# A two-layer hybrid decoder trunk: the first two column blocks computed side by side, rope steps spaced by ticks, reciprocals applied one tile at a time

**Profile.** The page is one execution under the profiler, slowest core; times in us unless marked ns, Lnnn a source line. Parts: engine busy times, 40 slices in busy tenths (PEclk is TensorE's granted clock), DMA queues, the critical chain, the costliest instruction groups (busy, mean ns, idle before and its releaser), DMA issues.

```text
span 1569.3 us, 26190 instructions
## 1 busy us (share of the span) xinstructions
PE 1541.7 (98%) x10404; PEld 1420.8 (91%) x10404; DVE 944.9 (60%) x1827; ACT 669.9 (43%) x1324; POOL 172.8 (11%) x312
## 2 busy tenths in 40 slices
PE   6999999999999999999999999999999999999999
PEld 6999899999999999999998889888999878888887
DVE  7677587677778544334335776876787774532221
ACT  7777566623322423223236775666232342321211
POOL 0000665400000000000000006643000000000000
PEclk9999999999999999999999999999999999999999
DMA  6222111123212223334332222112232122234442
GB/s 264 85 83 104 57 55 55 55 83 110 82 55 81 81 81 118 127 124 156 128 128 106 81 81 81 55 58 78 82 108 67 69 81 84 105 114 156 132 151 68
DMA packets 38297, 151.77 MB, mean 97 GB/s; under 512 B 5264, under 2 KB 13984, under 8 KB 22944
## 3 DMA queue, kind: packets, MB, share of 16 engines
q1 hardware_dynamic: 38176, 150.10, 28.3%
HBM read 141.22 MB, written 8.59 MB: 95 GB/s over the span
## 4 chain that ended last, share of the span: by engine, by line
PE 89%; DVE 7%; issue 2%; POOL 1%; ACT 0%; DMA 0%; SPq 0%; DVEq 0%; POOLq 0%
PE ps_gemm L980 77%; PE ps_mix L891 2%; PE ps_mix L810 2%; PE ps_mix L856 2%; PE ps_mix L824 1%; PE ps_gemm L785 1%; DVE w_lo L1047 1%; DVE h_att L1376 1%; DVE h_qp L1339 1%; DVE h_k L1347 1%; DVE rstd L1065 1%; PE ps_mix L852 1%; PE ps_mix L934 1%; PE ps_mix L949 1%; PE ps_mix L951 0%
## 5 line engine op out<-in xcount | busy, mean ns | idle before, releaser
L980 PE MATMUL ps_gemm<-x_hi,w_hi 128*128 128x264 f32 (+1 forms) x2240 | 557.7, 314 | 13.4 <-DVE w_lo L1047 10.3
L980 PE MATMUL ps_gemm<-x_hi,w_lo 128*128 128x264 f32 (+1 forms) x2240 | 542.2, 307 | 0.0
L980 PE MATMUL ps_gemm<-x_lo,w_hi 128*128 128x264 f32 (+1 forms) x2240 | 541.7, 307 | 0.0
L980 PEld LDWEIGHTS ps_gemm<-x_hi,w_hi 128*128 128x128 f32 x2240 | 364.4, 189 | 34.7 <-DVE w_lo L1047 10.7
L980 PEld LDWEIGHTS ps_gemm<-x_hi,w_lo 128*128 128x128 f32 x2240 | 362.7, 189 | 19.5
L980 PEld LDWEIGHTS ps_gemm<-x_lo,w_hi 128*128 128x128 f32 x2240 | 362.3, 189 | 16.9
L570 ACT ACTIVATE w_hi<-w_stage 128x512 fp32r<-128x512 f32 x464 | 266.3, 619 | 161.4 <-DVE z L1127 122.7
L1047 DVE TENSOR_TENSOR w_lo<-w_stage,w_hi 128x512 fp32r<-128x512 f32 x392 | 255.2, 688 | 70.1 <-ACT w_hi L570 65.1
L980 PE MATMUL ps_gemm<-mixed_hi,w_lo 128*128 128x264 f32 (+1 forms) x768 | 205.2, 322 | 0.0
L980 PE MATMUL ps_gemm<-mixed_lo,w_hi 128*128 128x264 f32 (+1 forms) x768 | 205.0, 321 | 0.0
L980 PE MATMUL ps_gemm<-mixed_hi,w_hi 128*128 128x264 f32 (+1 forms) x768 | 203.9, 320 | 0.0
(11 more groups left out here) (180 smaller groups left out, 1517.3 us busy)
## 6 DMA issues: line engine op xcount, KB each, us to landing
w_stage<-in_w_in SPq DMA_DIRECT2D x83, 1024.0 KB, 4.9
w_stage<-in_w_out SPq DMA_DIRECT2D x32, 1024.0 KB, 5.3
x_in<-in_xT SPq DMA_DIRECT2D x4, 1056.0 KB, 10.1
res<-in_xT SPq DMA_DIRECT2D x16, 264.0 KB, 5.4
h1T<-z SPq DMA_DIRECT2D x16, 264.0 KB, 5.8
res<-h1T SPq DMA_DIRECT2D x16, 264.0 KB, 5.3
a_rden<-rden SPq DMA_DIRECT2D x32, 128.0 KB, 4.8
out<-z SPq DMA_DIRECT2D x16, 256.0 KB, 5.6
```

The costliest lines, as they stand in the source:

```text
L980: ins = pe.matmul(g[:, bank, 0:size], ws, xs[:, k, c:c + size], start=tick == 0 and i == 0, stop=tick == TICKS - 1 and i == 2)
```

**Old kernel.**

- time, median of 3: 1571.52 us (1570.84 to 1571.66)
- the profiled execution: 1571.08 us
- its span in the trace: 1569.3 us
- TensorE matmul busy: 1541.7 us, 98%
- VectorE busy: 944.9 us, 60%
- ScalarE busy: 669.9 us, 43%
- GpSimd busy: 172.8 us, 11%

**Task.**

```python
def rms_norm(x, g):
    x32 = x.astype(jnp.float32)
    y = x32 * lax.rsqrt(jnp.mean(x32 * x32, axis=-1, keepdims=True) + RMS_EPS)
    return (y * g.astype(jnp.float32)).astype(x.dtype)

def hybrid_layer(h, norm_g, w_in, lb, q_norm_g, k_norm_g, sinks, hgrn_norm_g,
                 pool_w, pool_scale, w_out, pos, valid):
    xn = rms_norm(h, norm_g)
    proj = xn @ w_in                       # 2048 -> 5376 columns, 528 tokens
    qa, fa, ia, ga, qb, kb, vb, gb, uc, gc = jnp.split(proj, splits, axis=-1)
    oa = hgrn2_mixer(qa, fa, ia, lb, valid)                     # gated recurrence, 4 heads
    ya = rms_norm(oa, hgrn_norm_g)
    qh = rope(rms_norm(qb, q_norm_g), pos)                      # 16 query heads of 64
    kh = rope(rms_norm(kb, k_norm_g), pos)                      # 2 key heads of 64
    yb = swa_sink_attention(qh, kh, vb, sinks)                  # window 128, division by the denominator
    yc = multiscale_pool(uc, valid, pool_w, pool_scale)
    mixed = jnp.concatenate([ya * silu(ga), yb * silu(gb), yc * silu(gc)], axis=-1)
    return h + mixed @ w_out
```

**Change tried.** The first two column blocks (v and k of layer 0) are computed together: for each of the 16 row pieces of x, TensorE does six matmuls for block 0 and, except at four of them, six for block 1; block 1's last four follow at the end. x comes in six pieces, the first two of one row piece each, and the weights of both blocks in thirds between them, two of these pieces on ScalarE's queue. Two matmuls on zeros go ahead. In this stretch only 4 of the 16 squares of x are taken; the other 12 are taken in block 2, one at each tick. ScalarE copies the raw sums of both blocks out of PSUM, and VectorE multiplies them by 1/rms later, in block 3, tick 6; 1/rms itself is started at block 3, tick 4 (before: block 1, tick 11). Blocks 2 to 5 of layer 0 are taken out at ticks of their own. The nine rope steps of layer 0 now stand 13 ticks apart, from block 3, tick 8 on; in layer 1 they stay 16 apart. In both layers the matmul for the norm of a rope step writes to another PSUM tile than before, and the two swaps of 32 partitions that ScalarE did are done by GpSimd. Small preparations (lower bounds, masks) are spread over blocks 2 to 10. The reciprocal denominators of attention, which multiplied four tiles in a row at tick 6 of blocks 23 and 25, multiply one tile each at ticks 4, 8, 10 and 14.

```diff
@@ -55,10 +55,42 @@
 
 
 def mini_tick(n):
-    return {"rms": RMS_TICK, "pool": POOL_TICK}.get(MINI[n][0], MINI_TICK)
-
-
-EARLY_SQUARES = 8
+    return POOL_TICK if MINI[n][0] == "pool" else MINI_TICK
+
+
+def slot_minis(n):
+    return n in MINI and MINI[n][0] in ("pool", "hnorm")
+
+
+RMS_AT = (3 * TICKS + 4, 1 * TICKS + 11)
+ROPE_AT = ([3 * TICKS + 8 + 13 * r for r in range(9)], [TICKS * (2 + r) for r in range(9)])
+ROPE_MINI, ROPE_LAST = (5, 8), (13, 17)
+LATE_OUT = {0: 3 * TICKS + 6, 1: 3 * TICKS + 6, 2: 58, 3: 71, 4: 84, 5: 96}, {0: 1 * TICKS + 12}
+V_AT = (3 * TICKS + 8, 2 * TICKS + 1)
+
+
+def rope_at(layer, n, tick, after):
+
+    at = TICKS * n + tick - after
+    return ROPE_AT[layer].index(at) if at in ROPE_AT[layer] else None
+
+
+def chunks_out(N, tick):
+
+    layer, n = divmod(N, len(IN_CHUNKS) + KC)
+    if tick == 0 and N and not (n and n - 1 in LATE_OUT[layer]):
+        yield N - 1
+    for c in LATE_OUT[layer]:
+        if LATE_OUT[layer][c] == TICKS * n + tick:
+            yield N - n + c
+
+
+X_PIECES = ((0, 1), (1, 2), (2, 4), (4, 8), (8, 12), (12, 16))
+EARLY_SQUARES = {3: 0, 6: 1, 9: 2, 12: 3}
+N_EARLY = len(EARLY_SQUARES)
+SECOND_SKIPS = (3, 7, 11, 15)
+WARM_MATMULS = 2
+SECOND_HI = {1: (2, 2), 4: (2, 3), 6: (3, 0), 8: (3, 1), 10: (3, 2), 12: (3, 3)}
 ROPE_CHUNKS = list(range(1, 10))
 NROPE = len(ROPE_CHUNKS)
 TANH_CHUNKS = [n for n, (kind, _) in enumerate(IN_CHUNKS) if kind in ("gate", "hq")]
@@ -87,7 +119,7 @@
 ATT_Q0 = [0, len(ATT_B[0])]
 
 
-RECIP_LOAD_SLOTS, RECIP_SLOTS, RECIP_TICK = (22, 24), (23, 25), 6
+RECIP_LOAD_SLOTS, RECIP_SLOTS, RECIP_TICKS = (22, 24), (23, 25), (4, 8, 10, 14)
 
 
...
@@ -414,32 +450,40 @@
                             meta = all_[j, kv, i, 0, 0:N_META].unsqueeze(0).broadcast_to([64, N_META])
                             sp.dma_start(rdb[rows, i, 0:N_META], meta).then_inc(s_rdi, 16)
 
-            def load_x(q):
-                sp.dma_start(xin[:, 4 * q:4 * q + 4], xT[:, 4 * q:4 * q + 4]).then_inc(s_x[q], 16)
-
-            sp.dma_start(prm_sb[:], prm).then_inc(s_prm0, 16)
+            def load_x(i):
+                ks = slice(*X_PIECES[i])
+                sp.dma_start(xin[:, ks], xT[:, ks]).then_inc(s_x[i], 16)
+
+            def load_first_w(c, k0, k1, done):
+                sp.dma_start(wst[:, c, k0:k1].rearrange("p k c -> p (k c)"), w_in[0, c, :, k0 * P:k1 * P])\
+                  .then_inc(done, 16)
+
             load_x(0)
-            sp.dma_start(wst[:, 0, 0:4].rearrange("p k c -> p (k c)"), w_in[0, 0, :, 0:4 * P]).then_inc(s_wfirst, 16)
+            load_first_w(0, 0, 4, s_wq[0][0])
             load_x(1)
-            sp.dma_start(wst[:, 0, 4:].rearrange("p k c -> p (k c)"), w_in[0, 0, :, 4 * P:]).then_inc(s_w[0], 16)
             load_x(2)
+            load_first_w(0, 4, 8, s_wq[0][1])
             load_x(3)
-            load_w(1)
-            sp.dma_start(pw_sb[:].rearrange("p l g c -> p l (g c)"), pool_w).then_inc(s_prm, 16)
-            sp.dma_start(cst[:], c_f32).then_inc(s_prm, 16)
-            sp.dma_start(cst2[:], c_mask).then_inc(s_prm, 16)
+            load_first_w(0, 8, 16, s_w[0])
+            load_first_w(1, 8, 16, s_w[1])
+            load_x(4)
+            load_x(5)
             for N in range(NTOT):
                 layer, n = divmod(N, NC)
                 if N + 2 < NTOT:
                     load_w(N + 2)
-                if n == 0:
+                if N == 0:
+                    sp.dma_start(pw_sb[:].rearrange("p l g c -> p l (g c)"), pool_w).then_inc(s_prm, 16)
+                    sp.dma_start(cst[:], c_f32).then_inc(s_prm, 16)
+                    sp.dma_start(cst2[:], c_mask).then_inc(s_prm, 16)
+                if n == (0 if layer else 2):
 
                     sp.wait_ge(s_xlo, 16)
...
@@ -540,9 +584,25 @@
                 pool.tensor_tensor(den[0:nq, 4 * q:4 * q + 4], st_den[0:nq, Q % 4], st_es[0:nq, Q % 4], ALU.add)\
                     .then_inc(s_ads, 1)
 
+            def rope_swap(layer, n):
+
+                R = NROPE * layer + ROPE_CHUNKS.index(n)
+                zi = (NC * layer + n) % 2
+                c0, w = span(layer, n)
+                pool.wait_ge(s_z, NC * layer + n + 1)
+                if R:
+                    pool.wait_ge(s_ropeo, R)
+                for quarter in range(2):
+                    a, b = 32 * quarter, 32 * (quarter ^ 1)
+                    pool.tensor_copy(tb[a:a + 32, PAD + c0:PAD + c0 + 2 * w],
+                                     z[b:b + 32, zi, PAD + c0:PAD + c0 + 2 * w]).then_inc(s_swap, 1)
+
             for N in range(NTOT):
                 layer, n = divmod(N, NC)
                 for tick in range(TICKS):
+                    r = rope_at(layer, n, tick, 0)
+                    if r is not None:
+                        rope_swap(layer, r + 1)
                     if 1 <= tick <= 4 and n and CHUNKS[n - 1][0] == "u":
                         pooling(N - 1, tick - 1)
                     at = att_at(layer, n, tick, EXP_LAG)
...
@@ -581,19 +641,31 @@
                     act.wait_ge(s_ss, 16 * layer + k - 1)
                 act.activation((ta_, tb_)[k % 2], src, ACT.Square).then_inc(s_xsq, 1)
 
+            def raw_out(N):
+
+                act.wait_ge(s_gemm, N + 1)
+                act.activation(halves(zs(N), 0, T // 2), banks(N, T // 2), ACT.Copy).then_inc(s_raw, 1)
+
+            act.dma_start(prm_sb[:], prm).then_inc(s_prm0, 16)
+            for c, q in ((1, 0), (1, 1)):
+                act.dma_start(wst[:, c, 4 * q:4 * q + 4].rearrange("p k c -> p (k c)"),
+                              w_in[0, c, :, 4 * q * P:4 * (q + 1) * P]).then_inc(s_wq[c][q], 16)
             act.wait_ge(s_prm0, 16)
             act.wait_ge(s_eps, 1)
-
-            act.wait_ge(s_lb, 1)
-            act.activation(lbt[:, 2:4], lbt[:, 0:2], ACT.Exp).then_inc(s_lb, 1)
             for k in range(KC):
-                if k % 4 == 0:
-                    act.wait_ge(s_x[k // 4], 16)
+                for i, (k0, _) in enumerate(X_PIECES):
+                    if k == k0:
+                        act.wait_ge(s_x[i], 16)
                 x_high(0, k, xin[:, k])
-                if 1 <= k <= EARLY_SQUARES:
-                    x_square(0, k - 1, xin[:, k - 1])
-                if k % 4 == 0:
-                    w_high(0, k // 4)
+                if k == 0:
+                    w_high(0, 0)
+                    w_high(1, 0)
+                if k % 4 == 2 and k < 12:
+                    w_high(0, k // 4 + 1)
+                if k % 4 == 3 and k < 12:
+                    w_high(1, k // 4 + 1)
+                if k in EARLY_SQUARES:
+                    x_square(0, EARLY_SQUARES[k], xin[:, EARLY_SQUARES[k]])
 
             for N in range(NTOT):
                 layer, n = divmod(N, NC)
...
@@ -605,21 +677,9 @@
                         zz = zs((N - 1) % 2)
                         c0, w = span(pl, pn)
                         cols = slice(c0, c0 + 2 * w)
-                        if kind not in ("v", "u", "hi"):
+                        if kind not in ("v", "u", "hi", "k", "q"):
                             act.wait_ge(s_z, N)
-                        if kind in ("k", "q"):
-                            R = NROPE * layer + ROPE_CHUNKS.index(pn)
-                            if R:
-                                act.wait_ge(s_ropeo, R)
-                            act.activation(ta_[:, cols], zz[:, cols], ACT.Square).then_inc(s_sq, 1)
-                            act.activation(sqh[:, cols], zz[:, cols], ACT.Square).then_inc(s_sqh, 1)
-
-                            for quarter in range(2):
-                                a, b = 32 * quarter, 32 * (quarter ^ 1)
-                                act.activation(tb[a:a + 32, PAD + c0:PAD + c0 + 2 * w],
-                                               z[b:b + 32, (N - 1) % 2, PAD + c0:PAD + c0 + 2 * w], ACT.Copy)\
-                                   .then_inc(s_swap, 1)
-                        elif kind in ("gate", "hq"):
+                        if kind in ("gate", "hq"):
 
                             act.activation(ta_[:, cols], zz[:, cols], ACT.Tanh, scale=0.5).then_inc(s_th, 1)
                         elif kind == "hf":
@@ -630,12 +690,37 @@
                         elif kind == "out" and pl < DEPTH - 1:
                             x_high(pl + 1, idx, zz)
                             x_square(pl + 1, idx, zz)
-                    if tick in HI_TICKS and N + 1 < NTOT:
+                    r = rope_at(layer, n, tick, 0)
+                    if r is not None:
+
+                        rn = r + 1
+                        R = NROPE * layer + r
+                        zi = (NC * layer + rn) % 2
+                        zz = zs(zi)
+                        c0, w = span(layer, rn)
+                        cols = slice(c0, c0 + 2 * w)
+                        act.wait_ge(s_z, NC * layer + rn + 1)
+                        if R:
+                            act.wait_ge(s_ropeo, R)
```

(180 more changed lines are left out.)

84 lines of the change are left out of this document (46 added, 38 removed).

**Outcome.** The edit hardly moved the run time (-0.26%).

The changed kernel takes 1567.18 us (1566.35 to 1568.63, nine runs) against 1571.52 us: the ratio is 0.9974, with a 95% interval of 0.9966 to 0.9983. That is 4.3 us won where 8.7 were forecast, and above the top of the stated range (1567.0 us). The span of the profiled execution went from 1569.3 to 1565.3 us.

The account below looks back on a forecast made before the run. TensorE was taken to set the end, starved only at the start: 9 us won there, all on the path, less 0.5 us charged for VectorE in blocks 2 and 3. Forecast 1562.8 us, between 1559.3 and 1567, chance of faster 0.93.

Parts of the forecast that it names:

- two blocks of matmuls for each arriving piece of x: Blocks 0 and 1: TensorE runs nearly without a break, both end near 33 us instead of 42, 9 us won.
- One term of the start: Start of block 0: with smaller first pieces of x, TensorE's first matmul comes near 6.5 us instead of 9.23.
- the 2.5 charged: Blocks 0 and 1: about 2.5 us added to 23.5 us of matmuls for slower first ones and some short waits.
- I charge 0.5 us: Blocks 2 and 3: VectorE's 12 sums and 6 w_lo, about 12.8 us in 11.7, and evictions cost 0.5 us.
- the only later waits that they could touch are small: After the start: denser rope steps and GpSimd's swaps lie beside a full TensorE and could touch only small waits.
- The named way to a slower time: Blocks 3 to 10: 13-tick rope chain and slower swaps make w_lo late, about 1.5 us in eight blocks; 1575 us, slower 0.03.
- The reciprocals one by one: Attention's reciprocal denominators, applied one tile at a time, may save some tenths of a us.

**Why the prediction was right about the start and wrong by half on the whole.**

The forecast was 1562.8 us, 8.7 less than before; measured were 1567.18 us, 4.3 less.

**Main cause of the gain: two blocks of matmuls for each arriving piece of x.** The forecast said that TensorE, starved by VectorE and ScalarE while x is split, would run nearly without a break, and that blocks 0 and 1 would end near 33 us instead of 42. They ended at 33.22 us, which put TensorE 8.9 us ahead of the kernel before at the same amount of work. With only the order of the two blocks put back (block 0, then block 1) the kernel took 1573.85 us, 6.7 more than the changed one, so more than the whole net gain of 4.3: TensorE made 43 and 65 matmuls in the windows from 10 and from 20 us instead of 73 and 84. Part of that is the clock, which was granted at 0.55 from 10 to 20 us with one block at a time and at 0.93 with two. The remaining 2 us of the 8.9 belong to the rest of the new start and were not taken apart.

**One term of the start missed by a microsecond.** The first matmul came at 7.45 us, not near 6.5. The slow matmuls of the beginning cost 1.5 us (nine pairs in 3.73 us, where full rate is 0.245 us a pair) and the short waits about 0.7, together a little less than the 2.5 charged. The sum was 32.5 us, called 33; that the measured 33.22 lies so near is in part luck.

**The step that failed: "I charge 0.5 us", and "the only later waits that they could touch are small".** Everything behind the start was taken to lie beside a full TensorE, since its busy share there was 100% before. But the change also put the norm of x, the transposes of v and nine rope steps on new ticks, and each of these makes TensorE wait for the end of a chain through ScalarE and VectorE. In the changed kernel four gaps stand there, 0.6 us before the transposes and 1.7, 1.2 and 0.4 us before the norm matmuls of the first, fifth and eighth rope step (the norm matmul sums the squares of a rope step, and what it waits for is VectorE's low part of these squares). They are 3.9 us in all. Each also cost about 0.25 us beyond its idle time, by the distance from the last projection matmul ahead of it to the first behind it, since the matmuls around a gap don't overlap as they do elsewhere. Together that is 4.9 us of a lead of 8.9. I had added up VectorE's work in block 2 (12.8 us in 11.7), not the length of the chain. From the norm matmul of x (48.55 us) to the first rope norm matmul (58.86 us) it is 10.3 us, while the nine ticks, the norm of x and the transposes between them give 7.5: Ln, a table load, Exp, two take-outs, two squares, a high part of the weights, the high and low parts of v, another take-out, and then the low squares.

**That it was placement and not load is shown** by starting the transposes, the take-outs of blocks 2 to 5 and the rope steps three ticks later, with the same instructions and the same 13-tick spacing: 1563.25 us, 3.9 less (3.3 less when each is held against the runs of the kernel before beside it), a lead of 8.2 us instead of 4.0 at block 11, and 0.5 us of waits instead of 3.9. The gain over the kernel before is then 7.7 us where 8.7 were forecast. With only the norm matmuls two ticks later, it took 1565.49 us: the first gap shrank to 0.2 us, the one at the fifth stayed, because there the split of the keys sat inside the chain from one norm matmul to the next (11.36 us against 10.0).

**The named way to a slower time had the right kind and the wrong wait.** It said that the 13-tick chain would make w_lo, the low parts of the weights, late in eight blocks, for 1575 us. w_lo was never late there; the low squares were, at three of nine steps. How near that case lay, the kernel with the swaps put back on ScalarE shows: 1574.97 us, with 7.9 us of waits on the low squares. GpSimd's swaps were feared as slow; they took 0.62 us each (median, the longest 1.14), no more than ScalarE's 0.65, and their price was that VectorE's low squares took 1.15 us instead of 0.71 in four of the nine steps of layer 0. The Trainium skill, page "GPSIMD Engine Reference", section "1. Specifications", says that the two engines' interfaces to SBUF are shared and that VectorE instructions with two SBUF inputs feel it. The low squares have two such inputs, and the trace agrees: 0.71 us in every step with the swaps on ScalarE.

**The reciprocals one by one were forecast to save some tenths; they saved nothing that can be measured.** Applied four in a row, as before, the kernel took 1567.88 us. One by one they cost 1.9 us of the lead at block 23 in layer 0, because VectorE waits 2.6 us for the DMA of the first at tick 4 (0.9 us at tick 6); 1.2 us come back by block 27, and layer 1 wins about 0.7 us. In the kernel with the rope steps three ticks later, whose TensorE was further ahead, they cost more: the wait was 3.4 us, and of the lead of 8.2 us at block 11 6.6 were left at block 26 and 7.3 at the last block, which is about what is missing there to the forecast. The reciprocals together in that kernel were not tried.

One more term of the chain: for 1/rms ScalarE loads a table before Ln and another before Exp, 1.28 us each, and the second one lies on the chain in each rope step. The Trainium skill, page "ScalarE: Activation LUTs", section "Table sets: the hidden batching unit", says that one set holds both functions, so that Ln followed by Exp needs one load. The trace differs: it shows two loads in each step. That one load fewer would shorten the chain by 1.28 us was not tried.

**What to carry to other kernels.**

A stretch at 100% busy tells that its waits are covered, not by how much. When a change speeds up what comes ahead of it or moves its hand-overs, add up the chain from one TensorE hand-over to the next through every queue on the way, with what stands before it in those queues, and hold it against the ticks between them; the sum of an engine's work says too little. Work tied to fixed places (here the split of the keys) can fall inside such a chain or into its idle part, and a shift of the rope steps and what feeds them by three ticks, with nothing else changed, was worth more than 3 us here.

**What the runs showed of the hardware that was not expected.**

- With the swaps on ScalarE, a TensorE wait of 3.2 us was followed by a granted clock of 0.62 over the next 4 us, half speed in part of them (matmul pairs 0.44 us apart instead of 0.24, the 1.2 GHz level of 2.4), and 21 matmuls instead of 35. A wait of 2.3 us was followed by 1.00 for 1 us and then by 0.54 from 138 to 140 us. After waits of up to 1.7 us in the changed kernel and of 2.0 us in the kernel before (ended at 38.13 us) the granted clock stayed at 1.00.
- At the start, after two warming matmuls of 3.5 us and a wait of 2.5 us, the granted clock was 0.66 from 10 to 12 us and 1.00 from 12 us on with the two blocks side by side; with one block at a time it was 0.50 from 12 to 18 us. In the kernel before the record shows 1.00 from the start, though its matmul pairs stand 0.44 us apart from 9.83 to 13.79 us: there the distance of the pairs tells the speed, and the granted clock doesn't.
- VectorE's low squares, a subtraction with two inputs in SBUF, took 1.15 us instead of 0.71 in the four steps in which they began just after one of GpSimd's copies (at 99.00 us, the copy at 98.96). That copy took its usual 0.62 us; the one before it, beside other work of VectorE, took 1.08 us.
